# First mixer of a two-block kernel: single-column sums and 16-column products split and placed among dense products

## The diff under test

- Level 0: `tok(0)` is done after x and ahead of `sparse_sums`; the sums of the last two squares go to bank 2 instead of banks 6 and 7. The compression's 128 products of `cmp` are split in two halves around x of level 1.
- `mod_sum` takes a range of columns. Row 2 is summed in two halves in level 2 behind the dense tiles `win(20)` and `win(21)`, row 3 in two halves in `wout`.
- `compressed_scores` is split by token half: one half before `scores(2)`, the other after y of level 5.
- Tail: `nsa_turn(1, 0)` and `nsa_turn(1, 1)` are done ahead of the second half's delta rule output; the splits of the first two `wout` tiles are done earlier on ScalarE and VectorE; `gz` is scaled in level 4 and the maxima of round 2 are taken ahead of the last update.

The diff, with context lines cut:

```diff
@@ -567,16 +567,18 @@
                     norm_sum(k, j - 2)
+                    if j in (3, 5):
+                        mod_sum(3, 1, 2 * (j - 3), 4)
                 mod_sum(4)
...
             norm(0)
-            def mod_sum(n, way=1):
+            def mod_sum(n, way=1, first=0, count=KC):
                 pe.wait_ge(ada_used, KC * (n + 1) - 1 + way)
-                for m in range(KC):
+                for m in range(first, first + count):
                     w = slice(m * P, (m + 1) * P)
@@ -584,7 +586,8 @@
                         last = pe.matmul(mod_row(n)[:, m:m + 1], src, ones[:, 0:1], start=True, stop=True)
-                last.then_inc(S("mod_summed"), 1)
+                if first + count == KC:
+                    last.then_inc(S("mod_summed"), 1)
             for n in range(2):
@@ -660,7 +663,6 @@
                     pe.wait_ge(S("win_kept"), 20)
-                    pe.wait_ge(S("sparse_logs"), 1)
                 for t in range(TT):
@@ -674,12 +676,9 @@
                 pe.wait_ge(*after("kv_scaled", 1))
-                pe.wait_ge(S("win_kept"), 20)
                 for c in range(2):
                     pe.matmul(ps[:, 4 + c, :], ones, sq[:, c * 512:(c + 1) * 512], start=True, stop=True)
-                for c in range(2):
-                    last = pe.matmul(ps[:, 6 + c, SEQ:2 * SEQ], ones, sq[:, (4 + c) * SEQ:(5 + c) * SEQ], start=True, stop=True)
-                last.then_inc(S("heads_summed"), 1)
+                pe.matmul(bank(2), ones, sq[:, 4 * SEQ:6 * SEQ], start=True, stop=True).then_inc(S("heads_summed"), 1)
@@ -737,20 +736,20 @@
-            def compressed_scores():
+            def compressed_scores(t):
...
                 pe.wait_ge(S("scores_kept"), 2)
-                for t in range(TT):
-                    for h in range(NH):
-                        c = (NH * t + h) * CPAD
-                        last = pe.matmul(ps[:, 4, c:c + CPAD], proj[:, C_NQ + h, t * P:(t + 1) * P], kc[:, :], start=True, stop=True)
+                for h in range(NH):
+                    c = (NH * t + h) * CPAD
+                    last = pe.matmul(ps[:, 4, c:c + CPAD], proj[:, C_NQ + h, t * P:(t + 1) * P], kc[:, :], start=True, stop=True)
                 last.then_inc(S("nsa_sc"), 1)
...
-            behind_x = [[sparse_sums], [lambda: tok(0)], [lambda: win(20)], [lambda: win(22)], [lambda: scores(0)], [lambda: scores(2)]]
-            behind_y = [[lambda: tiles("cmp", cmp)], [hidden_summed, lambda: mod_sum(2), lambda: tok(1)], [compressed, lambda: win(21)],
-                        [compressed_sum, lambda: win(23)], [lambda: scores(1)], [compressed_scores]]
+            behind_x = [[lambda: tok(0), sparse_sums], [lambda: tiles("cmp", cmp, 4)], [lambda: win(20), lambda: mod_sum(2, 1, 0, 4)], [lambda: win(22)],
+                        [lambda: scores(0)], [lambda: compressed_scores(0), lambda: scores(2)]]
+            behind_y = [[lambda: tiles("cmp", cmp, 0, 4)], [lambda: tok(1), hidden_summed], [compressed, lambda: win(21), lambda: mod_sum(2, 1, 4, 4)],
+                        [compressed_sum, lambda: win(23)], [lambda: scores(1)], [lambda: compressed_scores(1)]]
@@ -764,6 +763,7 @@
                     pe.wait_ge(S("inv_TT"), l)
+                    pe.wait_ge(S("sparse_logs"), 1)
                     for p in range(8):
@@ -787,7 +787,6 @@
                 if t and h < 2:
-                    pe.wait_ge(S("row_kept"), 2)
                     pe.wait_ge(S("og_gated"), 1)
@@ -819,8 +818,6 @@
-            pe.wait_ge(S("scores_kept"), 2)
-            mod_sum(3)
             pe.wait_ge(S("inv_xs"), l)
@@ -854,15 +851,15 @@
             nsa_out(0, 3)
+            nsa_turn(1, 0)
             og_sum(0)
+            nsa_turn(1, 1)
             pe.wait_ge(S("vnew_made"), 1)
...
             last.then_inc(step("og1_made"), 1)
-            nsa_turn(1, 0)
-            nsa_turn(1, 1)
             nsa_out(1, 0)
@@ -1245,7 +1242,7 @@
                 act.activation(rs[:, 8:12, :].rearrange("p a b -> p (a b)"), bank(4, 2), ACT.Ln, bias=epsc[:, :], scale=1.0 / HEAD)
-                act.activation(rs[:, 12:14, :], ps[:, 6:8, SEQ:2 * SEQ], ACT.Ln, bias=epsc[:, :], scale=1.0 / HEAD).then_inc(S("sparse_logs"), 1)
+                act.activation(rs[:, 12:14, :].rearrange("p a b -> p (a b)"), bank(2), ACT.Ln, bias=epsc[:, :], scale=1.0 / HEAD).then_inc(S("sparse_logs"), 1)
                 act.wait_ge(S("sparse_logs"), 1)
@@ -1341,6 +1338,8 @@
             exps(1, range(2), 2)
+            for g in range(LEAD):
+                split_hi(act, T["wout"][g])
             act.wait_ge(S("nsa_max"), 3)
@@ -1357,16 +1356,14 @@
             mix_hi(0)
+            turned_kept(4)
             og_rooted(0)
+            turned_kept(5)
             og_hi(0)
-            for g in range(LEAD):
-                split_hi(act, T["wout"][g])
             og_square(1)
-            turned_kept(4)
-            turned_kept(5)
             og_rooted(1)
+            turned_kept(6)
             og_hi(1)
-            turned_kept(6)
             turned_kept(7)
@@ -1713,7 +1710,7 @@
-                dve.wait_ge(S("nsa_sc"), 1)
+                dve.wait_ge(S("nsa_sc"), TT)
                 for t in range(TT):
@@ -1777,7 +1774,6 @@
             masked(3)
-            row_kept(2)
             split_lo(dve, ahead(T["win"][20]))
@@ -1785,6 +1781,7 @@
             masked(4)
+            row_kept(2)
             updated(3)
@@ -1796,6 +1793,9 @@
             maxima(0)
+            dve.wait_ge(S("win_kept"), 24)
+            gz = flat(proj[:, C_GZ:C_GZ + 4, :])
+            dve.tensor_scalar(gz, gz, prm[:, 80:81], None, mul).then_inc(S("gz_made"), 1)
             ada(RAW1 + 14, 2)
@@ -1806,14 +1806,11 @@
             weighed(0)
+            maxima(2)
             updated_T(6)
-            maxima(2)
-            row_kept(3)
-            dve.tensor_copy(mod[:, 40:48], prm[:, 144:152])
-            dve.wait_ge(S("win_kept"), 24)
-            gz = flat(proj[:, C_GZ:C_GZ + 4, :])
-            dve.tensor_scalar(gz, gz, prm[:, 80:81], None, mul).then_inc(S("gz_made"), 1)
+            for g in range(LEAD):
+                split_lo(dve, T["wout"][g])
             weighed(1)
@@ -1823,8 +1820,6 @@
             og_lo(0)
-            for g in range(LEAD):
-                split_lo(dve, T["wout"][g])
             og_gated(1)
@@ -1835,9 +1830,12 @@
                 ada(RAW1 + 16 + j, 1)
+                if j == 6:
+                    row_kept(3)
                 dve.wait_ge(tile_used, nth(g))
...
             tiles("wout", wout)
+            dve.tensor_copy(mod[:, 40:48], prm[:, 144:152])
             link(factors(1, slice(32, 40), mod_row(4), 7))
```

## The computation

```python
mod = silu(c) @ ada_w + ada_b                  # six rows of 1024: shift1, scale1, gate1, ...
h = rmsnorm(x, norm1_w) * (1 + scale1) + shift1
proj = h @ w_in
...
# gated delta rule, chunks: (I + A)^-1 by levels, then
u = t_mat @ (v * beta); w = t_mat @ (k_beta * exp(gc))
v_new = u_i - w_i @ state
o_i = qd_i @ state + a_i @ v_new
state = state * gl_i + swapaxes(kd_i) @ v_new
...
# sparse attention: compressed keys and values, selected, window
hid = silu(blocks @ w1); k_cmp = rmsnorm(hid @ w2); v_cmp = ...
s_c = q @ k_cmp^T                              # 15 compressed keys, padded to 16
x = x + gate1 * (concat(o_g, o_n) @ w_out)
```

## The kernel as it stood

| what | value |
|---|---|
| median time | 727.66 us (724.65 to 728.36) |
| profiled execution, its own time | 726.1 us |
| its span on the slowest core (core 3) | 724.3 us |
| spans of the other cores | 712.1 to 722.2 us |
| TensorE (PE) busy, share of span | 585.1 us, 81% |
| VectorE (DVE) busy | 435.9 us, 60% |
| ScalarE (ACT) busy | 320.4 us, 44% |
| chain that ended last, by engine | PE 62%, DMA 12%, DVE 8%, ACT 7%, POOL 6%, issue 3% |
| mean granted clock of core 3 | 0.864 |

### Its profile

One profiled execution on the slowest core, in us unless ns is written; L12 is line 12 of the kernel. 1 busy time (PEld: TensorE's weight loads), 2 busy tenths in 40 slices (PEclk: granted clock), 3 DMA queues, 4 the chain that ended last, 5 costly groups with the idle time before them and its releaser, 6 DMA issues.

```text
span 724.3 us, 11449 instructions; the slowest of 8 cores (712.1 to 724.3 us)
## 1 busy us (share of the span) xinstructions
PE 585.1 (81%) x4689; PEld 502.4 (69%) x4689; DVE 435.9 (60%) x690; ACT 320.4 (44%) x560; POOL 78.2 (11%) x91
## 2 busy tenths in 40 slices
PE   3489989799998998999999999989989975000566
PEld 2489968699997898999999899978756631000111
DVE  2776676665755487999978744475633414897000
ACT  3055586423326446666656633364353211497000
POOL 0010000000000000000000010010000002778720
PEclk9569999989969898999999999999999997555555
DMA  8994434795300399987756465543998999999995
GB/s 258 346 299 125 140 112 157 221 297 194 102 27 1 120 322 337 350 275 237 241 169 195 148 206 187 175 150 126 314 343 288 318 333 311 318 329 322 324 332 183
DMA packets 46293, 167.14 MB, mean 231 GB/s; under 512 B 5432, under 2 KB 5744, under 8 KB 46112
## 3 DMA queue, kind: packets, MB, share of 16 engines
q1 hardware_dynamic: 36000, 130.57, 55.5%
q0 software_dynamic: 10240, 35.83, 15.2%
HBM read 166.24 MB, written 0.14 MB: 230 GB/s over the span
## 4 chain that ended last, share of the span: by engine, by line
PE 62%; DMA 12%; DVE 8%; ACT 7%; POOL 6%; issue 3%; SPq 1%; DVEq 0%; ACTq 0%
PE ps L386 12%; PE ps L388 12%; PE ps L387 12%; PE ps L911 4%; DMA wrows<-in_v,idx 4%; DMA raw<-in_w_ada 4%; DMA raw<-in_v,idx 3%; POOL more L533 2%; PE ps L1007 2%; POOL wrows L533 2%; POOL raw L533 1%; PE ps L1008 1%; PE ps L1009 1%; DVE wlo L381 1%; POOL vrows L533 1%
## 5 line engine op out<-in xcount | busy, mean ns | idle before, releaser
L386 PE MATMUL ps<-hhi,whi 128*128 128x256 f32 x672 | 198.9, 296 | 10.8 <-DVE hlo L1524 8.3
L387 PE MATMUL ps<-hlo,whi 128*128 128x256 f32 x672 | 193.1, 287 | 0.0
L388 PE MATMUL ps<-hhi,wlo 128*128 128x256 f32 x672 | 193.0, 287 | 0.0
L386 PEld LDWEIGHTS ps<-hhi,whi 128*128 128x128 f32 x672 | 131.5, 196 | 15.9 <-issue 12.1
L387 PEld LDWEIGHTS ps<-hlo,whi 128*128 128x128 f32 x672 | 132.2, 197 | 0.4 <-issue 0.2
L388 PEld LDWEIGHTS ps<-hhi,wlo 128*128 128x128 f32 x672 | 132.0, 196 | 0.0
L381 DVE TENSOR_TENSOR wlo<-raw,whi 128x1024 fp32r<-128x1024 f32 x61 | 74.4, 1222 | 47.2 <-ACT whi L375 47.2
L381 DVE TENSOR_TENSOR wlo<-more,whi 128x1024 fp32r<-128x1024 f32 x55 | 67.0, 1222 | 46.8 <-ACT whi L375 46.8
L375 ACT ACTIVATE whi<-raw 128x1024 fp32r<-128x1024 f32 x61 | 64.3, 1055 | 42.8 <-DMA raw<-in_w_win 24.1
L375 ACT ACTIVATE whi<-more 128x1024 fp32r<-128x1024 f32 x55 | 58.0, 1055 | 42.6 <-PE ps L388 28.1
L1090 PE MATMUL ps<-wrows,wsel 128*32 128x256 f32 x64 | 8.2, 634 | 57.3 <-DVE wsel L2052 56.1
(11 more groups left out here) (433 smaller groups left out, 1041.5 us busy)
## 6 DMA issues: line engine op xcount, KB each, us to landing
raw<-in_w_ada SPq DMA_DIRECT2D x31, 512.0 KB, 10.6
more<-in_w_up SPq DMA_DIRECT2D x24, 512.0 KB, 14.5
raw<-in_w_win SPq DMA_DIRECT2D x22, 512.0 KB, 10.9
raw<-in_w_up SPq DMA_DIRECT2D x19, 512.0 KB, 10.6
more<-in_w_down SPq DMA_DIRECT2D x14, 512.0 KB, 4.3
more<-in_w_pq SPq DMA_DIRECT2D x10, 512.0 KB, 18.2
more<-in_w_ada SPq DMA_DIRECT2D x9, 512.0 KB, 11.6
spare<-in_w_ada SPq DMA_DIRECT2D x8, 512.0 KB, 8.2
```

The source lines that it names most:

```text
L386: pe.matmul(o, wh, bh, start=start, stop=False, skip_group_check=True)
L387: pe.matmul(o, wh, bl, start=False, stop=False, skip_group_check=True)
L388: return pe.matmul(o, wl, bh, start=False, stop=stop, skip_group_check=True)
```

## Measured

The edit hardly moved the run time (-0.46%).

| | before | after |
|---|---|---|
| median time, 20 runs each | 725.82 us | 721.27 us |
| ratio of after to before | | 0.9954, 95% interval 0.9934 to 0.9975 |
| profiled execution, its own time | 726.1 us | 721.07 us |
| its span on the slowest core | 724.3 us | 719.3 us |
| median of the eight cores' spans | 717.2 us | 716.8 us |

The ratio says 3.3 us faster (1.8 to 4.8 us), under half of the 7 us that the sum had forecast. In some executions of every kernel one or both dies run at a lower granted clock; the ratios leave these out, and where too few others are left the lowest times are given instead.

What follows compares the result with a forecast made beforehand. The prediction took TensorE to bound the first mixer. Its terms summed as 3 + 1 + 3 - 2.5 + 4.5 - 2 = 7 us saved, with 720.5 us the likeliest time and a range of 715.5 to 726 us.

Steps and rivals of the forecast that it cites:

- TensorE bounds the mixer: First mixer, 145 to 228 us: TensorE busy for the whole of most stretches, in three of them at clock 0.50.
- Level 0, about 3 us: Level 0: the first token tile, 2.9 us of dense products, fills TensorE's 2.14 us wait for the squares; about 3 us saved.
- the half clock around 156 us: The 7 us at half clock there should go, saving 2 to 3 us, part lost again as level 2 waits on VectorE.
- Row 3's sum leaves the last level: Between last x and y: the 3.41 us sum leaves, x and y get 3 us back, waits take some; 3 us net.
- Compressed scores wait: First half of the compressed scores waits for round 1's kept scores, behind VectorE's scaling of gz; 2 to 3 us lost.
- Tail, 4 to 5 us: Tail: moving two wout tile splits removes 2.96 us idle and part of the half clock after it; 4 to 5 us saved.
- Row 3's sums in `wout`, 2 us: In wout: the row 3 sums moved out of the last level come back as 2 us lost.
- the forecast's strongest way to a slower kernel: New waits bring two half-clock stretches of 7 us or more, ending at 729 us; chance of slower by over 0.5% 0.06.
- The other wait feared: Ahead of x of level 2: a new wait of about 3 us that could bring a half-clock stretch of 7 us or more.

## Afterwards

### Why the prediction was right in direction and too large in size

The main cause of the gain is the tail: with the splits of two `wout` tiles and two turns (transposes of attention weights) moved ahead, and nothing else changed, the stretch from the delta rule's output for the second token half to the last attention product falls from 17.2 us to 9.7 us on the median of the eight cores, and the next block's first dense products (the up products) begin 5.2 us earlier. Without the tail's part the rest of the change makes the kernel slower: the up products begin 4.2 us later than before. The main cause of the small net is the split of the compressed scores: put back in one piece, the stretch from x of level 5 to x of level 6 takes 9.8 us instead of 14.3 us, and the kernel takes 714.83 to 717.92 us in three executions instead of 721.27 us (a ratio to before of 0.9839, interval 0.9815 to 0.9863, but against other executions of before than the 0.9954 of the change).

Step by step:

- **TensorE bounds the mixer.** Held up to the up products: each stretch that got shorter or longer there moved their start. The end of the kernel follows less exactly: 4.8 us at the up products gave 5.7 us at the median span of one execution, and 3.5 us over more executions, when the compressed scores were put back in one piece; the change's own 2.5 us gave 0.4 us in the profiled pair and 4.4 us over more executions.
- **Level 0, about 3 us, and the half clock around 156 us, 2 to 3 us with part of it lost again, 1 us net in the sum.** Too large: 1.4 us together, on the median core, from x of level 0 to x of level 3 (1.4 to 2.3 us in the four kernels with these levels). The two can't be judged apart, since a token tile, half of the compression and the sums of row 2 change levels. The token tile fills the wait for the squares and the sums of squares are back at full clock (1.88 us instead of 3.58 us), but TensorE waits 0.78 us ahead of the tile, and 1.88 us for the logs as in before. The half clock around 156 us was 6.8 us on the slowest core of before, from which the term was sized, and 3.4 us on six of the eight. Level 2, where the sums of row 2 now stand (twice 0.95 us), gave back 2.3 us.
- **Row 3's sum leaves the last level, and with the x and y beside it at full clock 3 us net are won there.** This is a step that failed. It was sized by core 3 of before, where the sum ran at half clock for 3.41 us and the y beside it took 3.65 us. That was the slowest core; only two of eight cores had that long stretch of half clock (14 us, between 200 and 217 us), three had 3 us there and three none. From x of the last level to the delta rule's output for the second token half, the median core took 18.74 us before and 17.75 us with all of the change but the tail: 1.0 us. On the three cores of before without half clock there the stretch took 17.5 us, so without the clock the sums' leaving gains nothing: TensorE waits for the copy of x there anyway. Put back into the changed kernel, the sums again cost nothing on the three cores without half clock behind them (18.8 us with and without), and 1.1 us on the median core; they gave back 1.8 us in `wout`. The forecast took one core's luck with the clock for a cost of the kernel.
- **Compressed scores wait, 2 to 3 us lost.** The other step that failed. The wait was right (2.88 us against about 3 us; by itself it cost 2.1 us on the one core where no half clock followed), the term wrong: 4.5 us on the median core, because the half clock comes with it on all eight cores, around 195 to 200 us, and the scores behind it (1.06 us a pair instead of 0.59 us) and part of the first y run at half speed. The forecast named this as a danger and left it out of the sum.
- **Tail, 4 to 5 us.** Too small: 7.5 us behind the second half's delta rule output, less 1.0 us of turns moved ahead of it. The chain was read rightly: ScalarE's two splits (1.99 us) ahead of the second square, then TensorE idle for 2.96 us, then half clock for 3 to 7 us on all eight cores. With the splits alone moved the stretch shrank by 3.9 us; the turns gave the rest. In the changed kernel with the tail put back, the idle of 2.96 us and the half clock came back.
- **Row 3's sums in `wout`, 2 us.** Held: 1.8 us.

With sizes from the median core the sum is 1.4 + 1.0 - 4.5 + 6.5 - 1.8 = 2.6 us. The up products begin 2.5 us earlier, and the ratio says 3.3 us (1.8 to 4.8 us). The time, 721.27 us, lies 0.8 us from the forecast of 720.5 us; that closeness is partly luck, since before itself measured 725.82 us over 20 runs where three had given 727.66 us.

That a new half-clock stretch would come was the forecast's strongest way to a slower kernel. It came in level 5, and the kernel was faster all the same, since the tail gave more. The other wait feared, ahead of x of level 2, was at most 2.55 us and 0.98 us or less on three cores; two of eight cores had half clock there, for 3.4 us, where before all eight had, for 3.4 or 6.8 us.

### What to carry to other kernels

Size a saving from the median over the cores, and from more than one execution where there is one, not from the slowest core's trace alone: where TensorE's clock falls differs from core to core, and half-clock durations counted once per kernel overstate a change. Before light work is moved into a gap, look at what it waits for on the other engines; here about 1 us of products placed ahead of ready ones brought a wait of 2.88 us and, with the clock behind it, cost 4.5 us. In a chain that runs from engine to engine, work for the next stage (here two tile splits) is best moved ahead of the chain, even when it is only 2 us.

### What the runs showed of the hardware

TensorE's granted clock fell to its lower level (1.2 GHz, 0.50) around idle stretches of 2.87 to 2.96 us, at the latest 2 us behind their end, on all eight cores in four places (level 5 of after and of the kernel without the tail's part, the tail of before and of that kernel), on seven of eight at the same place of level 5 with row 3 summed in the mixer again, and behind 1.07 and 0.92 us in the tail (with the splits alone moved) on none. Behind the wait of 2.1 us at level 0 of before it fell on six of eight cores, behind the waits of 2.55 and 2.38 us ahead of x of level 2 of after on neither of the two cores that had them: the length of the idle stretch alone doesn't tell. In before it also stood at half around 156 us, behind 16-column and one-column products with at most 0.9 us of idle at a time, on all eight cores. The Trainium skill, TensorE: Matmul & The Clock Gate, Part 1 (The HAM clock gate), says that the clock is throttled by default and that activity releases it, and names two states. The traces of before and after agree: their clock records hold 0.50 and 1.00 and nothing between (0.84 in a row above is a mean over 3 us), and in the four slices near the end of after in which PE's busy tenths are 0 the clock stands at 5. A third value was seen once: in the profiled execution of the changed kernel run once more, four cores stood at 0.81 where the other four stood at 1.00.

How long the clock stays down differs between cores that do the same work: between 200 and 217 us of before two cores had 14 us of it, three had 3 us and three none. With 30.7 us of half clock the slowest core of before began its up products 6.9 us behind the median core, and it kept 7.1 us of that to the end of its span.
